# Storing y from other queues, and the last output unit one column tile at a time

### Which function is being tuned?

```python
D_MODEL, SEQ, DEC_BATCH, DEC_SEQ = 2048, 256, 8, 8      # 256 prompt rows and 8 x 8 sample rows
...
def odd_mixer(h, buf, w_in, conv_w, w_out):
    L = h.shape[1]
    u, g_in, g_out, z = split_cols(h @ w_in, (CONV_WIDTH, CONV_WIDTH, CONV_WIDTH, CONV_WIDTH))
    cin = g_in * u
    ext = jnp.concatenate([buf.astype(cin.dtype), cin], axis=1)
    conv = ext[:, 0:L] * conv_w[0]
    for i in range(1, CONV_K):
        conv = conv + ext[:, i:i + L] * conv_w[i]
    y = g_out * conv * jax.nn.silu(z)
    return y @ w_out, ext[:, -(CONV_K - 1):]
...
    for layer in range(DEPTH):                          # DEPTH = 2
        mod = (cond @ ada_w[layer].astype(jnp.float32)
               + ada_b[layer].astype(jnp.float32)).astype(x.dtype)[:, None, :]
        shift, scale, gate = jnp.split(mod, 3, axis=-1)
        h = rms_norm(x, norm_w[layer]) * (1 + scale) + shift
        if layer % 2 == 0:
            ...                                         # attention and gated recurrence, even_mixer
        else:
            o = layer // 2
            out, cb = odd_mixer(h, state_conv[o], odd_w_in[o], odd_conv_w[o], odd_w_out[o])
            cs.append(cb)
        x = x + gate * out
```

### What does the change do?

The stores of y leave GpSimd. For output units 0 to 6 ScalarE issues them one unit later, behind its split of the last quarter. Output unit 7 is computed by a function of its own: all of k for the first 128 columns, then all of k for the second. The transposes of output unit 6 stand in the middle of the first half, those of unit 7's first half in the middle of the second half. For the second half VectorE signals after each 128-row block, and each block is transposed and copied by itself; the load queue (SP) stores the two prompt blocks, ScalarE the sample block. The loops of ScalarE over the output units are unrolled.

```diff
--- before.py
+++ after.py
@@ -285,6 +285,7 @@
     e_cs, e_cst, e_cso = sem("cin_ready"), sem("cs_transposed"), sem("cs_evac")
     e_z, e_y, e_yh = sem("z1_sigmoid"), sem("y_f32"), sem("y_hi")
     f_x, f_t, f_e, y_out = sem("x2_ready"), sem("x2_transposed"), sem("y_evac"), sem("y_stored")
+    l_dot, l_x, l_t, l_e = sem("last_tile_summed"), sem("last_x2_ready"), sem("last_transposed"), sem("last_evac")
     passthru = sem("cache_copied")
 
     def wview(w):
@@ -483,6 +484,10 @@
             for p in range(2):
                 load_unit(U_OUT1 + 2 * i + p, w_out1, (2 * i + p) * UC)
         loop(sp, 4, out1)
+        for t in range(2):
+            sp.wait_ge(l_e, t + 1)
+            sp.dma_start(o["y_p"][0, t * P:(t + 1) * P, D - P:D], ynat[:, t, D - P:D]).then_inc(y_out, 16)
+        sp.wait_ge(y_out, 16 * 27)
 
 
     @block.gpsimd
@@ -610,13 +615,6 @@
             pool.dma_start(o["sc_p"][0, 0][:, ds(i * UC, UC)], csn[0:2]).then_inc(stored, 16)
             pool.dma_start(o["sc_s"][0].rearrange("b r d -> (b r) d")[:, ds(i * UC, UC)], csn[32:48]).then_inc(stored, 16)
         loop(pool, 8, conv_state_out)
-        for u in range(8):
-            pool.wait_ge(f_e, u + 1)
-            c = slice(u * UC, u * UC + UC)
-            for t in range(2):
-                pool.dma_start(o["y_p"][0, t * P:(t + 1) * P, c], ynat[:, t, c]).then_inc(y_out, 16)
-            pool.dma_start(o["y_s"].rearrange("b j d -> (b j) d")[:, c], ynat[0:NS, 2, c]).then_inc(y_out, 16)
-        pool.wait_ge(y_out, 16 * 24)
         pool.wait_ge(stored, 16 * 17)
         pool.wait_ge(hs_out, 16 * HH)
         pool.wait_ge(hp_out, 16 * HH)
@@ -1151,11 +1149,43 @@
                 unit((i + U_OUT1 // 2, i * 2 + U_OUT1 + p), p, yh, yl, 3 * KC)
                 if not (first and p == 0):
                     y_rows(2 * i + p - 1, 1 - p)
+        def last_unit():
+
+            U = U_END - 1
+            pe.wait_ge(bank_free[1], U // 2 + BOFF)
+            for m in range(2):
+                out = pproj[:, 2 + m, 0:T]
+                cs = slice(m * P, m * P + P)
+                for q in range(4):
+                    if m == 0:
+                        pe.wait_ge(lo_ready, 4 * U + q + 1)
+                    for k in range(QK):
+                        kk = QK * q + k
+                        mm(out, wh[:, q, k, cs], yh[:, kk, :], start=(kk == 0), stop=False)
+                        mm(out, wh[:, q, k, cs], yl[:, kk, :], start=False, stop=False)
+                        last = mm(out, wl[:, q, k, cs], yh[:, kk, :], start=False, stop=(kk == KC - 1))
+                    if q == 3:
+                        last.then_inc(l_dot, 1)
+                    if m == 0 and q == 1:
+                        y_rows(6, 0)
+                    if m == 1 and q == 1:
+                        pe.wait_ge(l_x, 1)
+                        for t in range(3):
+                            r = P if t < 2 else NS
+                            last = tr(bank[3][0:r, t * P:t * P + P], xo[1][:, 0, t * P:t * P + r], ident[:])
+                        last.then_inc(f_t, 1)
+            pe.wait_ge(f_e, 7)
+            for t in range(3):
+                r = P if t < 2 else NS
+                pe.wait_ge(l_x, t + 2)
+                tr(bank[t][0:r, 0:P], xo[1][:, 1, t * P:t * P + r], ident[:]).then_inc(l_t, 1)
+
         out1(0)
         with pe.Fori(1, 3) as i:
             out1(i)
-        out1(3)
-        y_rows(7, 1)
+        unit((3 + U_OUT1 // 2, 6 + U_OUT1), 0, yh, yl, 3 * KC)
+        y_rows(5, 1)
+        last_unit()
 
 
     @block.scalar
@@ -1580,24 +1610,39 @@
             act.wait_ge(f_t, u + 1)
             for t in range(3):
                 r = P if t < 2 else NS
-                last = A(ynat[0:r, t, ds(u * UC, UC)], bank[t][0:r, 0:UC], ACT.Copy)
+                last = A(ynat[0:r, t, u * UC:u * UC + UC], bank[t][0:r, 0:UC], ACT.Copy)
             last.then_inc(f_e, 1)
 
-        def out1(i):
-            first, last = (isinstance(i, int) and i == n for n in (0, 3))
-            for p in range(2):
-                more = not (last and p == 1)
-                for q in range(3 if more else 0):
-                    split_hi(U_OUT1 + 2 * i + p + 1, q)
-                if not (first and p == 0):
-                    y_rows(2 * i + p - 1)
-                if more:
-                    split_hi(U_OUT1 + 2 * i + p + 1, 3)
-        out1(0)
-        with act.Fori(1, 3) as i:
-            out1(i)
-        out1(3)
-        y_rows(7)
+        def y_store(u, c):
+
+            act.wait_ge(f_e, u + 1)
+            for t in range(2):
+                act.dma_start(o["y_p"][0, t * P:(t + 1) * P, c], ynat[:, t, c]).then_inc(y_out, 16)
+            act.dma_start(o["y_s"].rearrange("b j d -> (b j) d")[:, c], ynat[0:NS, 2, c]).then_inc(y_out, 16)
+
+        for u in range(7):
+            U = U_OUT1 + u
+            for q in range(3):
+                split_hi(U + 1, q)
+            if u:
+                y_rows(u - 1)
+            split_hi(U + 1, 3)
+            if u:
+                y_store(u - 1, slice(u * UC - UC, u * UC))
+        y_rows(6)
+        y_store(6, slice(6 * UC, 7 * UC))
+        act.wait_ge(f_t, 8)
+        for t in range(3):
+            r = P if t < 2 else NS
+            last = A(ynat[0:r, t, D - UC:D - P], bank[3][0:r, t * P:t * P + P], ACT.Copy)
+        last.then_inc(f_e, 1)
+        y_store(7, slice(D - UC, D - P))
+        for t in range(3):
+            r = P if t < 2 else NS
+            act.wait_ge(l_t, t + 1)
+            A(ynat[0:r, t, D - P:D], bank[t][0:r, 0:P], ACT.Copy).then_inc(l_e, 1)
+        act.wait_ge(l_e, 3)
+        act.dma_start(o["y_s"].rearrange("b j d -> (b j) d")[:, D - P:D], ynat[0:NS, 2, D - P:D]).then_inc(y_out, 16)
 
 
     @block.vector
@@ -2250,7 +2295,27 @@
                 around(U_OUT1 + 2 * i + p, lambda: residual(i, p, 80, f_x, xo[p]))
         loop(dve, 3, out1, (st, 4))
         around(U_END - 2, lambda: residual(3, 0, 80, f_x, xo[0]))
-        around(U_END - 1, lambda: residual(3, 1, 80, f_x, xo[1]), True)
+
+        def last_residual(m):
+
+            c = KC - 2 + m
+            g = mods[:, 80 + c, :]
+            ps, y = pproj[:, 2 + m, 0:T], xo[1][:, m, :]
+            if m == 0:
+                dve.wait_ge(f_t, 6)
+            dve.wait_ge(l_dot, m + 1)
+            if m == 0:
+                stt(y[:, 0:SEQ], ps[:, 0:SEQ], g[:, 0:1], acts[:, C_X1 + c, 0:SEQ], ALU.mult, ALU.add)
+            else:
+                for t in range(2):
+                    h = slice(t * P, t * P + P)
+                    stt(y[:, h], ps[:, h], g[:, 0:1], acts[:, C_X1 + c, h], ALU.mult, ALU.add).then_inc(l_x, 1)
+            st(tt(seqs(gtmp[:, m, :]), seqs(ps[:, SEQ:T]), g[:, 1:NSEQ][:, :, None].to_broadcast([P, NB, NJ]), ALU.mult))
+            st.settle()
+            tt(y[:, SEQ:T], acts[:, C_X1 + c, SEQ:T], gtmp[:, m, :], ALU.add).then_inc(l_x, 1)
+
+        for m in range(2):
+            last_residual(m)
 
     ctx.close()
```

### Where does the old version spend its time?

The page is one execution under the profiler, slowest core; times in us unless marked ns, Lnnn a source line. Parts: engine busy times, 40 slices in busy tenths (PEclk is TensorE's granted clock), DMA queues, the critical chain, the costliest instruction groups (busy, mean ns, idle before and its releaser), DMA issues.

```text
span 1338.1 us, 25475 instructions
## 1 busy us (share of the span) xinstructions
PE 1302.8 (97%) x10250; PEld 1205.1 (90%) x10250; DVE 740.2 (55%) x1460; ACT 570.5 (43%) x855; POOL 84.1 (6%) x161
## 2 busy tenths in 40 slices
PE   6899999999999999999999899999999999999996
PEld 3688898888898989899998899999999999999996
DVE  2545587665868777756444854444544454454441
ACT  3443346465656565654233633333332333333331
POOL 5000012000011111000000000000000000000101
PEclk9999999999999999999999999999999999999998
DMA  9999896565666666677795365564646445454550
GB/s 313 347 374 336 295 340 203 174 209 168 220 192 235 223 223 227 199 236 271 259 376 191 95 217 159 177 214 140 214 142 207 141 145 155 142 156 143 167 165 30
DMA packets 198644, 281.80 MB, mean 211 GB/s; under 512 B 9690, under 2 KB 161731, under 8 KB 197907
## 3 DMA queue, kind: packets, MB, share of 16 engines
q1 hardware_dynamic: 192514, 258.58, 58.6%
q0 software_dynamic: 5744, 21.51, 4.9%
q10 hardware_dynamic: 282, 0.23, 0.1%
HBM read 269.66 MB, written 12.47 MB: 211 GB/s over the span
## 4 chain that ended last, share of the span: by engine, by line
PE 93%; DVE 3%; DMA 1%; ACT 1%; issue 1%; ACTq 0%; POOL 0%; POOLq 0%; DVEq 0%
PE pproj L660 16%; PE pproj L662 15%; PE pproj L661 15%; PE pproj L678 8%; PE pproj L680 7%; PE pproj L679 7%; PE bank L635 7%; PE pproj L728 2%; PE pproj L729 2%; PE pproj L730 2%; PE pproj L772 1%; PE bank L937 1%; DMA raw<-in_even_w_in 1%; DMA acts<-in_state_conv 1%; PE bank L992 1%; PE bank L965 1%
## 5 line engine op out<-in xcount | busy, mean ns | idle before, releaser
L1612 DVE TENSOR_TENSOR wl<-raw,wh 128x1024 fp32r<-128x1024 f32 x180 | 219.6, 1225 | 275.5 <-ACT wh L1171 273.7
L660 PE MATMUL pproj<-hh,wh 128*128 128x320 f32 x1152 | 357.2, 310 | 0.0
L662 PE MATMUL pproj<-hh,wl 128*128 128x320 f32 x1152 | 356.0, 309 | 0.0
L661 PE MATMUL pproj<-hl,wh 128*128 128x320 f32 x1152 | 355.9, 309 | 0.0
L1171 ACT ACTIVATE wh<-raw 128x1024 fp32r<-128x1024 f32 x180 | 190.2, 1058 | 342.8 <-PE pproj L662 332.4
L660 PEld LDWEIGHTS pproj<-hh,wh 128*128 128x128 f32 x1152 | 216.2, 188 | 4.2 <-issue 4.1
L661 PEld LDWEIGHTS pproj<-hl,wh 128*128 128x128 f32 x1152 | 216.2, 188 | 0.0
L662 PEld LDWEIGHTS pproj<-hh,wl 128*128 128x128 f32 x1152 | 216.2, 188 | 0.0
L1190 ACT ACTIVATE wh<-raw 128x1024 fp32r<-128x1024 f32 x116 | 122.3, 1057 | 198.6 <-PE pproj L680 134.3
L678 PE MATMUL pproj<-hh,wh 128*128 128x320 f32 x640 | 205.6, 321 | 0.0
L680 PE MATMUL pproj<-hh,wl 128*128 128x320 f32 x640 | 197.7, 309 | 0.0
(11 more groups left out here) (339 smaller groups left out, 1666.7 us busy)
## 6 DMA issues: line engine op xcount, KB each, us to landing
adaw<-in_ada_w SPq DMA_DIRECT2D x152, 512.0 KB, 7.0
raw<-in_odd_w_in SPq DMA_DIRECT2D x128, 512.0 KB, 3.9
raw<-in_even_w_in SPq DMA_DIRECT2D x104, 512.0 KB, 5.5
ada<-in_ada_w SPq DMA_DIRECT2D x32, 512.0 KB, 9.1
raw<-in_even_w_out SPq DMA_DIRECT2D x32, 512.0 KB, 5.5
raw<-in_odd_w_out SPq DMA_DIRECT2D x32, 512.0 KB, 3.6
s<-in_state_hgrn POOLq DMA_DIRECT2D x8, 512.0 KB, 5.3
out_sh_s<-s POOLq DMA_DIRECT2D x8, 512.0 KB, 4.4
```

Of the source, the lines that this page charges most:

```text
L660: mm(out, wh[:, q, k, cs], oph[:, kk, :], start=(kk == 0), stop=False)
L661: mm(out, wh[:, q, k, cs], opl[:, kk, :], start=False, stop=False)
L662: last = mm(out, wl[:, q, k, cs], oph[:, kk, :], start=False, stop=(kk == KC - 1))
L1612: tt(wl[:, q], raw[:, q], wh[:, q].bitcast(F32), ALU.subtract).then_inc(lo_ready, 1)
```

### What were the times without the change?

| | before |
|---|---|
| time, median of 3 runs | 1342.12 us (1340.26 to 1344.65) |
| span of the profiled execution | 1338.1 us |
| PE busy | 1302.8 us (97%) |
| PEld busy | 1205.1 us (90%) |
| DVE busy | 740.2 us (55%) |
| ACT busy | 570.5 us (43%) |
| POOL busy | 84.1 us (6%) |
| chain that ended last | PE 93%; DVE 3%; DMA 1%; ACT 1%; issue 1% |
| HBM traffic over the span | 211 GB/s |

### Did it help?

The edit saved 0.53% of the run time.

The changed kernel takes 1334.32 us (median of 4 runs, 1332.97 to 1336.26) against 1342.94 us of before beside it (4 runs): a ratio of 0.9947, interval 0.9934 to 0.996, so 5.4 to 8.9 us less, 7.1 us by the ratio (the medians of these few runs lie 8.6 us apart). The forecast was 1340.2 us, in a range of 1337.0 to 1343.0 us.

What follows compares the result with a forecast made beforehand. TensorE was taken as the bound, with only the last 11.7 us able to shrink: last issue 1.7 us earlier, landing and closing unchanged, so about 1.7 us saved. Forecast 1340.2 us, range 1337.0 to 1343.0 us.

Steps and rivals of the forecast that it cites:

- within 0.3%: Whole kernel: the changed time lies within 0.3% of the time before, faster or slower; chance 0.83.
- The closing: End of the kernel, from the last store's landing to the end of the span: some 4.7 us, taken to stay.
- The chain to the last issue: Tail, behind the last matmul: VectorE, transpose, copy, then last issue at about 1329.6 us, 1.7 us before the old 1331.30.
- The transposes moved in front of the last matmul: Last output unit: nine transposes go ahead of the last matmul, about 1.0 us, so it ends at about 1327.4 us.
- The landing: Tail: a store lands about 2.1 us after its issue, the hardware queues as fast as GpSimd's.
- sooner: Tail, side case: the hardware queues' stores land sooner than GpSimd's, and the saving is perhaps 2.5 us.
- ScalarE's slack: Output units ahead of the tail: ScalarE idles 2.46 us before a split, so three stores per unit should fit.
- The slower outcome: Seven units: stores of over a microsecond each delay ScalarE's splits, TensorE ends at about 1348 us; slower by over 0.3%: 0.05.

### Why was the prediction wrong?

The time came out 7.1 us lower by the ratio (1334.32 us), below the forecast range of 1337.0 to 1343.0 us, and "within 0.3%" had been given 0.83.

**The step that failed: the closing was carried over.** The forecast took the stretch between the landing of the last store and the end of the span, about 4.7 us, as a fixed cost of ending ("some 4.7 us of closing remain") and kept it in the sum. It was GpSimd's. In the kernel before, GpSimd issued the last stores and waited for them; then a DRAIN instruction at the end of its program ran from 1333.56 for 3.99 us, and the other engines were released at 1338.05. The profile's page, its busy times and its chain of waits don't show it, since it is a sequencer instruction; the chain simply ended with the last store's issue, 6.3 us ahead of the end of the span. That gap was the sign to look at. With GpSimd free of y, its drain runs at 1220 us, and 0.32 us behind the last landing the kernel is over. This is the main cause of the outcome: 4.3 of the 6.7 us by which the span is shorter at an equal start (the two profiled spans are 1338.1 and 1334.6 us, but in the second the clock of TensorE, lower for longer in the first 215 us, made up most of a delay of 3.28 us in code that both share).

What shows it: with the stores alone moved and the last unit left as it was, the kernel took 5.6 us less (0.9945 to 0.9972 of before). With the last unit alone changed, and GpSimd storing and waiting, it took 1.9 us less (0.9977 to 0.9995), and a drain of 4.23 us stood at its end. In the changed kernel, a single wait added for GpSimd on the last landing put a drain of 2.03 us back on the path and made the tail, from VectorE's first piece behind the last matmul to the end, 6.1 instead of 4.0 us (before: 11.7 us; timed, 1336.97 against 1334.32 us). And with the stores of output units 0 to 6 back on GpSimd but the last unit's on the other queues, the tail was 3.95 us again: the drain, 3.74 us long, was over 6 us before the end.

The Trainium skill, page "VectorE: DVE Perf Modes", section "The DRAIN you can't avoid", states that the boilerplate DRAINs around a kernel are about 12 ns, constant, on all five engines. Here SyncE's was 0.01 us, but GpSimd's at the end of its program was 2.03 to 4.23 us; the measurement decides.

**The chain to the last issue: right in kind, 0.5 us too long.** The forecast put the last issue 1.7 us earlier than before. At an equal start it came 2.2 us earlier: 1332.36 - 3.28 = 1329.08 us against 1331.30 us. The mis-sized term is the stretch from VectorE's first piece behind the last matmul to the last issue, given as 2.2 us and measured as 1332.36 - 1330.67 = 1.7 us. VectorE's pieces took 1.0 us of it (1.1 forecast), the signal to TensorE 0.05 us (0.3 forecast), and transpose, copy and the signals between them 0.6 us (0.8 forecast).

**The transposes moved in front of the last matmul: right.** About 1.0 us was forecast. VectorE's first piece behind the last matmul came 4.27 us later than before, of which 3.28 us is the late start: 1.0 us.

**The landing: about right.** Taken as equal, with "sooner" as a side case. The wait for the stores ended 2.12 us behind the last issue from GpSimd in the kernel before, and 1.91 us behind the last one from ScalarE in the changed kernel. With the last unit alone changed, where GpSimd's last store has the size of ScalarE's (64 x 128), it was 2.11 us. The Trainium skill, page "DMA: Bandwidth & Descriptors", section "Specifications", gives the first byte as about 1 us from GpSimd's path and 0.6 us from the hardware path; the traces agree in direction, by 0.2 us from issue to landing at equal size.

**ScalarE's slack: right.** Its stores take 0.42 us each on its queue at the median, one of them 1.05 us, some 1.3 us a unit. The three of a unit end 1.3 us before TensorE lets the next split start (0.6 us in output unit 0, which has the slow one), and the offset between the two kernels' matmuls does not move through the output units. The slower outcome that the forecast had priced at 1348 us needed over a microsecond for each store.

The terms add up: 2.2 us (earlier last issue, the 1.0 us in front of the last matmul already taken off) + 0.2 us (landing) + 4.3 us (no drain behind it) = 6.7 us, as from the spans at an equal start; timed, 7.1 us (5.4 to 8.9 us).

Moved alone, the stores gave 4.8 us in the trace, the last unit 1.5 us, together 6.3 us where the change has 6.7 us. The other 0.4 us comes of doing both: with the old last unit, ScalarE issues three stores between its last two sets of copies and starts the second set 0.4 us later (2.98 instead of 2.59 us behind VectorE's first piece). In the changed kernel it issues them from 1327.77 to 1329.10, while the matmuls run to 1330.6.

### What carries over to other kernels?

When a span ends microseconds behind the landing of its last store, and the chain of waits ends before that, look at the single instructions of the last engine: a drain of GpSimd can be the end of the kernel. Let GpSimd finish early. Neither its last store nor its last wait should be what ends the program; its earlier stores cost nothing here where they were, and only the last few have to move. And where the start of a kernel varies by up to 3 us between executions, compare tails from a common instruction, not spans.

### What did the runs show of the hardware?

GpSimd's drain at the end of its program grows with what GpSimd stored in the whole execution. The transfers are counted from the issue instructions in the trace, and a row is one contiguous piece that a transfer writes:

| kernel | transfers issued by GpSimd | rows written | drain us | on the path |
|---|---|---|---|---|
| changed kernel; stores alone moved | 67 | 20592 | 2.03 | no |
| changed, GpSimd waits for the last store | 67 | 20592 | 2.03 | yes |
| changed, units 0 to 6 stored by GpSimd | 88 | 22832 | 3.74 | no |
| the same, GpSimd waits for the last store | 88 | 22832 | 3.74 | yes |
| before | 91 | 23152 | 3.99 | yes |
| last unit alone changed | 94 | 23472 | 4.23 | yes |
| changed, last store issued by GpSimd, none waited for | 68 | 20656 | 2.97 | yes |

From 67 to 94 that is (4.23 - 2.03) / 27 = 0.081 us for each, and the rows between lie on that line (67 + 21: 2.03 + 21 x 0.081 = 3.73; 67 + 24: 3.97). It isn't proportional to their number: the line would reach zero at some 42 transfers, and the early ones are of other shapes. Bytes are not what counts: the kernel before and the one with the last unit alone changed store the same bytes from GpSimd, and the drain is 3.99 and 4.23 us. Whether it is the transfers or their rows isn't shown, since here every three transfers of y bring 320 rows. What the drain does for each isn't shown by any run either. It doesn't depend on how recent they are: at 88 transfers it took 3.74 us both 1.7 us and 11.8 us behind the last issue.

The last row doesn't lie on the line. There the drain is recorded as beginning with the issue of the store, so it holds that 0.57 us too; without it 2.4 us are left, where the line gives 2.1 us, and the difference stays open.
